# A depthwise convolution of 31 taps on TensorE: banded tables per channel in place of masked taps over 32 channels

**Trace summary.** One profiled execution on the slowest core, in us unless ns is written; L12 is line 12 of the kernel. 1 busy time (PEld: TensorE's weight loads), 2 busy tenths in 40 slices (PEclk: granted clock), 3 DMA queues, 4 the chain that ended last, 5 costly groups with the idle time before them and its releaser, 6 DMA issues.

```text
span 3486.6 us, 69564 instructions; the slowest of 8 cores (3463.6 to 3486.6 us)
## 1 busy us (share of the span) xinstructions
PE 3407.9 (98%) x21298; PEld 1698.9 (49%) x21298; DVE 1792.2 (51%) x3603; ACT 1570.9 (45%) x3003; POOL 228.0 (7%) x422
## 2 busy tenths in 40 slices
PE   6999999999999999999999999999999999999998
PEld 3455544444555555444444555444445555554443
DVE  3326763465555655445523267435655555554555
ACT  4523324565566666333330143245656666652222
POOL 2101110000000000001100011000010000000111
PEclk9999999999999999999999999999999999999999
DMA  7641055568775757754454201555596757666344
GB/s 177 185 103 37 31 106 118 126 133 179 192 174 161 182 154 172 192 141 164 139 139 103 67 31 43 122 105 130 131 211 172 190 152 174 157 161 184 146 164 153
DMA packets 339538, 488.30 MB, mean 140 GB/s; under 512 B 55056, under 2 KB 265200, under 8 KB 336880
## 3 DMA queue, kind: packets, MB, share of 16 engines
q1 hardware_dynamic: 254160, 416.62, 41.2%
q0 software_dynamic: 85024, 67.25, 14.1%
HBM read 416.77 MB, written 134.25 MB: 158 GB/s over the span
## 4 chain that ended last, share of the span: by engine, by line
PE 87%; DMA 5%; DVE 4%; issue 2%; SPq 1%; ACT 1%; DVEq 0%; POOL 0%; ACTq 0%; POOLq 0%
PE ps L816 18%; PE ps L838 15%; PE ps L827 9%; PE ps L830 6%; PE ps L1025 6%; PE ps L801 6%; PE ps L807 4%; PE ps L930 3%; PE ps L804 3%; PE ps L834 3%; PE ps L811 3%; PE ps L981 3%; PE ps L963 2%; DMA sb<-x 2%; PE ps L1001 1%
## 5 line engine op out<-in xcount | busy, mean ns | idle before, releaser
L1097 ACT ACTIVATE sb<-ps 128x512 bf16<-128x512 f32 x832 | 495.7, 598 | 1193.8 <-PE ps L816 514.5
L816 PE MATMUL ps<-sb 128*128 128x512 bf16 x3072 | 726.8, 379 | 0.0
L838 PE MATMUL ps<-sb 128*128 128x512 bf16 x3072 | 699.5, 380 | 3.6 <-DMA sb<-w_in 2.9
L838 PEld LDWEIGHTS ps<-sb 128*128 128x128 bf16 x3072 | 291.5, 98 | 349.4 <-issue 30.9
L816 PEld LDWEIGHTS ps<-sb 128*128 128x128 bf16 x3072 | 295.3, 98 | 335.0 <-issue 1.4
L827 PE MATMUL ps<-sb 128*128 128x512 bf16 x1536 | 395.1, 379 | 8.4 <-DMA sb<-ys_d 8.3
L1423 DVE CUSTOM_DVE_ANT_0 sb<-ps,sb 128x360 f32<-128x360 f32 (+5 forms) x512 | 270.8, 566 | 187.4 <-PE ps L963 186.8
L1199 ACT ACTIVATE sb<-sb 128x360 bf16<-128x360 f32 (+5 forms) x512 | 314.2, 618 | 2.5 <-DVE sb L1423 2.5
L1287 DVE SCALAR_TENSOR_TENSOR sb<-sb,ps 128x512 bf16<-128x512 bf16 x256 | 175.7, 686 | 154.9 <-PE ps L827 150.8
L830 PE MATMUL ps<-sb 128*128 128x512 bf16 x1024 | 241.9, 379 | 0.0
L807 PE MATMUL ps<-sb 128*128 128x512 bf16 x1024 | 233.0, 384 | 8.3 <-DVE sb L1273 5.7
(11 more groups left out here) (115 smaller groups left out, 3869.7 us busy)
## 6 DMA issues: line engine op xcount, KB each, us to landing
sb<-ys_d SPq DMA_DIRECT2D x208, 512.0 KB, 5.3
sb<-x SPq DMA_DIRECT2D x96, 512.0 KB, 4.6
sb<-hc_d SPq DMA_DIRECT2D x64, 540.0 KB, 10.0
ys_d<-sb SPq DMA_DIRECT2D x64, 512.0 KB, 3.4
sb<-w_in POOLq DMA_DIRECT2D x24, 1024.0 KB, 14.0
acc_d<-sb SPq DMA_DIRECT2D x64, 256.0 KB, 3.6
sb<-acc_d SPq DMA_DIRECT2D x16, 1024.0 KB, 6.5
x<-sb SPq DMA_DIRECT2D x32, 512.0 KB, 5.5
```

What stands on the lines that cost most here:

```text
L816: ins = e.matmul(out, lhsT=wl[:, k, p["d_"] * 128:(p["d_"] + 1) * 128], rhs=hT[:, k, cols], start=(k == 0), stop=(k == 7))
L838: ins = e.matmul(out, lhsT=w[:, k, g * 128:(g + 1) * 128], rhs=hT[:, k, cols], start=(k == 0), stop=(k == 7))
L1097: e.activation(out=th[p["th"]], in_=src, func=AF.Tanh, scale=0.5).then_inc(s_za, 1)
```

**Timings so far.**

| | before |
|---|---|
| median of 3 runs | 3486.21 us |
| the profiled execution, its own time | 3488.11 us |
| the profiled execution, span of its slowest core | 3486.6 us |
| PE busy (TensorE matmul) | 3407.9 us, 98% |
| PEld busy (weight load, beside PE) | 1698.9 us, 49% |
| DVE busy (VectorE) | 1792.2 us, 51% |
| ACT busy (ScalarE) | 1570.9 us, 45% |
| DMA | 488.30 MB, mean 140 GB/s |
| chain that ended last | PE 87%, DMA 5%, DVE 4%, issue 2% |
| granted clock of TensorE, each core | 0.995 to 0.998 |

**Computes.**

```python
def conv_module(a, conv_w, conv_b, ln_g, ln_b):
    ga, gb = jnp.split(a, 2, axis=-1)
    h = ga * jax.nn.sigmoid(gb)
    h = lax.conv_general_dilated(
        h, conv_w[:, None, :], window_strides=(1,), padding=[(CONV_PAD, CONV_PAD)],
        dimension_numbers=('NWC', 'WIO', 'NWC'), feature_group_count=BRANCH_WIDTH) + conv_b
    return jax.nn.silu(layer_norm(h, ln_g, ln_b))


def hybrid_layer(...):
    h = rms_norm(x, norm_g)
    z = h @ w_in
    a_val, qkv, c_in, d_in, br_gates, merge_logits = jnp.split(z, IN_SPLITS, axis=-1)
    q, k, v = jnp.split(qkv, 3, axis=-1)
    ...
    y_a = fourier_mixer(a_val)
    y_b = neighborhood_attention(q, k, v, rpb)
    y_c = conv_module(c_in, conv_w, conv_b, conv_ln_g, conv_ln_b)
    y_d = spatial_gating(d_in, sgu_ln_g, sgu_ln_b, sgu_w, sgu_b)
    ys = jnp.stack([y_a, y_b, y_c, y_d], axis=2)
    ys = ys * jax.nn.silu(br_gates.reshape(B, T, N_BRANCH, BRANCH_WIDTH))
    proj = jnp.einsum('btnw,nwd->btnd', ys, w_branch)
    gates = jax.nn.sigmoid(merge_logits.reshape(B, T, N_BRANCH, D_MODEL))
    merged = jnp.sum(gates * proj, axis=2)
    return x + merged @ w_out
```

**Modification.** The input of the convolution is stored with tokens in rows (the GLU groups now take the activations as the stationary operand, as v does) and is loaded back as 43 windows of 126 tokens, one window for each 96 output tokens. ScalarE and VectorE turn each 32 channels of it to "window in the row". For each channel one matmul multiplies a banded table of 127 rows (the taps on 96 diagonals, the bias as a last row against a row of twos) with its 43 windows. The tables are read from DRAM as overlapping rows of one flat array, 32 channels in a load. Eleven channels share a bank; a copy evacuates them to the place of the input, tokens in rows. The LayerNorm's statistics are then bn_stats over 512 channels on VectorE, its scale and shift one activation on ScalarE, and 4 short matmuls a window with a reversed unit matrix turn the result to channels in rows, in chunks of 480 tokens. The gate of the convolution (columns 9) is computed after column group 10 and beside 11, and the attention starts later: its loads come in four portions from 7 groups into the passes on.

```diff
+CW = 96
+CP = CW + 30
+NW = 43
+CT = 506
+TL = 32 * CP + 2
...
+def conv_tables(w, b):
+
+    taps = np.zeros((L, W, CP), np.float32)
+    taps[:, :, CW - 1:] = w.transpose(0, 2, 1)
+    out = np.zeros((L, 2, 128 * CT), np.float32)
+    out[:, 0, :W * CP] = taps.reshape(L, W * CP)
+    out[:, 1, :W * CP] = np.repeat(b, CP, axis=1)
+    return out.reshape(L, 2, 128, CT)
...
+def windows(b):
+
+    return range(5 * b, min(5 * b + 5, NW))
+
+
+def chunk(b):
+
+    return slice(480 * b, min(480 * b + 480, T))
 
...
+        groups = [(c, g, b) for b in range(8) for g in range(4) for c in (7, 8)]
+        groups += [(10, g, b) for b in range(8) for g in range(4)]
+        gates = [(11, g, b) for b in range(8) for g in range(4)]
+        groups += gates[:8]
+        c0 = len(groups)
+        for j in range(50):
+            if j * 18 // 25 == (j + 1) * 18 // 25:
+                groups.append(gates[8 + j - j * 18 // 25])
             else:
-                for b in (2 * (it - 8), 2 * (it - 8) + 1):
-                    groups += [(10, g, b) for g in range(4)]
-            if 3 <= it < 11:
-                groups += [(9, g, it - 3) for g in range(4)]
-        gb0 = len(groups)
+                groups.append((9, j * 18 // 25 % 4, j * 18 // 25 // 4))
+        groups += gates[22:]
+        assert len(set(groups)) == len(groups) == 164
...
         for b in range(8):
-            put(sides, start[b + 2], ("XC", l, b))
+            put(sides, 8 * b + 12, ("XW", l, b))
+        for i in range(3):
+            put(sides, 16 + 4 * i, ("TL", l, i))
+        for i in range(48):
+            j = 74 + (c0 - 74) * i // 48
+            if i == 0:
+                put(sides, 71, ("CC", l, 0))
+                put(sides, 72, ("CC", l, 1))
+            if i % 3 == 0 and i // 3 + 2 < 16:
+                put(sides, j, ("CC", l, i // 3 + 2))
+            put(sides, j, ("CM", l, i))
+            if i % 3 == 2 and i // 3 + 3 < 16:
+                put(sides, j, ("TL", l, i // 3 + 3))
+        for b in range(9):
+            j = c0 + 42 * b // 8
+            nw = len(windows(b))
+            for i, n in enumerate(windows(b)):
+                put(sides, j + i, ("CS", l, b, n))
+                put(sides, j + nw + 1 + i // 2, ("CA", l, b, n))
+            put(sides, j + nw, ("CP", l, b))
             for g in range(4):
-                put(sides, start[b + 3] + 2 + 3 * g, ("CM", l, b, g))
-            s4 = start[b + 4]
-            put(sides, s4 + 1, ("CS", l, b))
-            put(sides, s4 + 3, ("CE", l, b))
-            put(sides, s4 + 5, ("CL", l, b))
-            for g in range(4):
-                put(sides, s4 + 6 + 2 * g, ("CN", l, b, g))
-            for g in range(4):
-                put(sides, s4 + 8 + 2 * g, ("CW", l, b, g))
-            for g in range(4):
-                put(sides, s4 + 10 + 2 * g, ("CG", l, b, g))
-            put(sides, s4 + 17, ("CST", l, b))
+                put(sides, j + nw + 7 + g // 2, ("CT", l, b, g))
+                put(sides, j + nw + 8 + g // 2, ("CW", l, b, g))
+                put(sides, j + nw + 10 + g // 2, ("CG", l, b, g))
+            put(sides, j + nw + 12, ("CST", l, b))
         for j in range(8):
-            i = groups.index((10, 0, j))
-            put(sides, i - 4 if j else start[7], ("YL", l, j))
-        put(sides, groups.index((9, 3, 7)) + 1, ("WP", l, 0))
-        groups += [(11, g, b) for b in range(8) for g in range(4)]
+            put(sides, groups.index((10, 0, j)) - 6, ("YL", l, j))
+        put(sides, groups.index((10, 3, 7)) + 2, ("WP", l, 0))
         m0 = len(groups)
         put(sides, m0, ("WP", l, 1))
...
-        ld = gb0 + 9
-        put(sides, ld, ("AK", l, 0), ("AT", l, 0), ("AQ", l, 0), ("AV", l, 0), ("AT", l, 1), ("AV", l, 1), ("AG", l, 0),
-            ("AQ", l, 1), ("AG", l, 1), ("AT", l, 2), ("AQ", l, 2), ("AG", l, 2), ("AK", l, 1))
+        ld = m0 + 7
+        put(sides, ld, ("AK", l, 0), ("AT", l, 0), ("AQ", l, 0), ("AV", l, 0), ("AG", l, 0))
+        put(sides, ld + 4, ("AT", l, 1), ("AV", l, 1), ("AQ", l, 1), ("AG", l, 1))
+        put(sides, ld + 9, ("AT", l, 2), ("AQ", l, 2), ("AG", l, 2))
+        put(sides, ld + 13, ("AK", l, 1))
         put(sides, ld + 6, ("AZ", l))
...
+    def pe_conv(e, l, i):
+        if i == 0:
+            e.wait_ge(s_mxd, 64 * (l + 1))
             fourier_over(e, l)
-        else:
-            e.wait_ge(s_cx, 2 * (i - 1))
-        for m in range(8):
-            for q in range(4):
-                ins = e.matmul(bank(4 + g % 2)[q * 32:(q + 1) * 32, :], lhsT=Wc[:, 4 * g + q, m, :], rhs=X[b % 2][:, 4 * g + q, 4 * m:4 * m + 512],
-                               start=(m == 0), stop=(m == 7), tile_position=(0, q * 32))
+        if i % 3 == 0:
+            e.wait_ge(s_ccd if i // 3 % 2 else s_cca, l * 8 + i // 6 + 1)
+            e.wait_ge(s_tl[i // 3 % 3], 32 * tile_count(l, i // 3))
+        if i >= 4:
+            evacuated(e, l, i - 4)
+        c, n = conv_batch(i)
+        for j in range(n):
+            o = (11 * (i % 3) + j) * CP
+            ins = e.matmul(bank(4 + i % 4)[:, j * NW:(j + 1) * NW], lhsT=Tt[i // 3 % 3][0:CP + 1, o:o + 128], rhs=Xc[i // 3 % 3][0:CP + 1, 11 * (i % 3) + j, :], start=True, stop=True)
         ins.then_inc(s_cm, 1)
 
-    def pe_conv_stats(e, l, b):
-        e.wait_ge(s_cx, 2 * (l * 32 + 4 * b + 4))
+    def pe_conv_transposes(e, l, b, g):
+        e.wait_ge(s_ap, l * NW + windows(b)[-1] + 1)
         if b:
-            e.wait_ge(s_cd, CDVE["CL", l, b - 1])
-        else:
-            e.wait_ge(s_mxd, 2 * 32 * (l + 1))
-        for g in range(4):
-            e.matmul(bank(6), lhsT=ones512, rhs=cx[b % 2][:, g * 512:(g + 1) * 512], start=(g == 0), stop=(g == 3))
-        for g in range(4):
-            ins = e.matmul(bank(7), lhsT=ones512, rhs=sq[:, g * 512:(g + 1) * 512], start=(g == 0), stop=(g == 3))
-        ins.then_inc(s_cs, 1)
+            e.wait_ge(s_sw, l * 36 + 4 * b + g - 3)
+        nt = chunk(b).stop - chunk(b).start
+        for i, n in enumerate(windows(b)):
+            w = min(CW, nt - CW * i)
+            ins = e.matmul(bank(4 + g)[:, CW * i:CW * i + w], lhsT=X[0:CW, n, g * 128:(g + 1) * 128], rhs=flip[0:CW, 0:w], start=True, stop=True)
+        ins.then_inc(s_tp, 1)
...
+
+        c, n = conv_batch(i)
+        return X[0:CW, :, c:c + n], bank(4 + i % 4)[0:CW, 0:n * NW].rearrange("p (c n) -> p n c", n=NW)
+
+    def conv_turn_ready(e, l, i):
+
+        if i < 3:
+            e.wait_ge(s_x, 16 * 9 * (l + 1))
+            e.wait_ge(s_mxd, 64 * (l + 1))
+        else:
+            e.wait_ge(s_cm, l * 48 + 3 * (i - 3) + 3)
+
+    def act_conv_turn(e, l, i):
+        conv_turn_ready(e, l, i)
+        e.activation(out=Xc[i % 3][0:CP + 1], in_=X[0:CP + 1, :, 32 * i:32 * i + 32].rearrange("p n c -> p c n"), func=AF.Copy).then_inc(s_cca, 1)
+
+    def act_conv_copy(e, l, i):
+        e.wait_ge(s_cm, l * 48 + i + 1)
+        dst, src = conv_copy(l, i)
+        e.activation(out=dst, in_=src, func=AF.Copy, scale=0.5).then_inc(s_cea, 1)
...
+    def act_conv_norm(e, l, b, n):
+        e.wait_ge(s_rp, 4 * (l * 9 + b + 1))
+        e.activation(out=X[0:CW, n, :], in_=X[0:CW, n, :], func=AF.Identity, scale=crs[0:CW, n:n + 1], bias=cnm[0:CW, n:n + 1]).then_inc(s_ap, 1)
...
+    def act_conv_swish(e, l, b, g):
+        k = 4 * b + g
+        nt = chunk(b).stop - chunk(b).start
+        e.wait_ge(s_tp, l * 36 + k + 1)
         e.wait_ge(s_pv, 16 * (l + 1))
...
-            e.wait_ge(s_cd, CDVE["CG", l, b - 1, g + 2])
-        e.activation(out=y5[g % 2], in_=t5[g % 2], func=AF.Silu, scale=pv[:, 4 + g:5 + g], bias=pv[:, 8 + g:9 + g]).then_inc(s_ca, 1)
+        if k >= 4:
+            e.wait_ge(s_cg, l * 36 + k - 3)
+        e.activation(out=y5[k % 4][:, 0:nt], in_=bank(4 + g)[:, 0:nt], func=AF.Silu, scale=pv[:, 4 + g:5 + g], bias=pv[:, 8 + g:9 + g]).then_inc(s_sw, 1)
...
+    def dve_conv_turn(e, l, i):
+        conv_turn_ready(e, l, i)
+        e.tensor_copy(out=Xc[i % 3][0:CP + 1], in_=X[0:CP + 1, :, 32 * i:32 * i + 32].rearrange("p n c -> p c n")).then_inc(s_ccd, 1)
+
+    def dve_conv_copy(e, l, i):
+        e.wait_ge(s_cm, l * 48 + i + 1)
+        dst, src = conv_copy(l, i)
+        e.tensor_scalar(out=dst, in0=src, scalar1=0.5, scalar2=None, op0=ALU.mult).then_inc(s_ced, 1)
+
+    def dve_conv_stats(e, l, n):
+        j = l * NW + n
+        if n == 0:
+            e.wait_ge(s_cea, 24 * (l + 1))
+            e.wait_ge(s_ced, 24 * (l + 1))
+        if j >= 2:
+            e.wait_ge(s_bs, 2 * j - 2)
+        k = 6 * (j % 2)
+        e.bn_stats(out=cst[0:CW, k:k + 6], in_=X[0:CW, n, :]).then_inc(s_bs, 1)
+        e.wait_ge(s_bs, 2 * j + 1)
+        e.bn_aggr(out=cmv[0:CW, n, :], in_=cst[0:CW, k:k + 6]).then_inc(s_bs, 1)
...
     def dve_conv_gate(e, l, b, g):
-        e.wait_ge(s_ca, CACT["CW", l, b, g])
+        k = 4 * b + g
+        nt = chunk(b).stop - chunk(b).start
+        e.wait_ge(s_sw, l * 36 + k + 1)
         e.wait_ge(s_zd, GRP[GC_GROUP[l, b]]["d"])
-        dst = gc[b % 2][:, g * 512:(g + 1) * 512]
```

(110 more changed lines are left out.)

194 lines of the change are left out of this document (67 added, 127 removed).

**Outcome.** The edit hardly moved the run time (+0.25%).

The changed kernel takes 3494.61 us (median of 21 runs), the kernel before 3485.42 us (median of 21). The ratio is 1.0025, interval 1.0014 to 1.0036: a quarter of a per cent slower, where 3425 us were forecast. In some executions of every kernel the cores of a die ran at a lower clock and took longer; medians count these, ratios and profiles do not.

What follows compares the result with a forecast made beforehand. TensorE was taken to bound the kernel where the change acts. From 3486 us, 59 us of its work and about 12 us of waits were subtracted and 10 us of new stalls added: 3425 us, range 3395 to 3465.

Steps and rivals of the forecast that it cites:

- the attention's later start: At the attention's start, TensorE idle 7.7 of 100 us: spread loads may give back some us a layer.
- The work removed: Convolution and statistics on TensorE: 156.8 us removed, 64 us of convolution and 33 us of turning matmuls added, about 59 less.
- about 10 us of new stalls: After the tables: VectorE's 43 bn_stats a layer and the gates, atop the groups' evacuations, add about 10 us in all.
- the strongest way to be slower: Convolution's stretch: table loads at 128 GB/s take 44 us a layer too long, about 3510 us; no separate chance given.
- The waits saved: 5.6 us of waits for the convolution input's load go, plus some at the attention's start; about 12 us in all.
- The denser VectorE: After the tables: 43 bn_stats a layer at about 0.69 us, plus gates and evacuations, within some 100 us.

**Why the prediction was wrong.**

Forecast was 3425 us: 59 us of TensorE's work gone, 12 us of waits saved, 10 us of new stalls. Measured were 3494.61 us. The work fell by more than forecast, but some 90 us were given back where 10 were forecast (core 5: 96.7 us less work, 5.8 us less time), and the slowest core ended 0.25% later. The main cause: TensorE waited for the loads of the new tables, and the attention's later start cost time where it was counted as a gain.

**The work removed: right in kind, too small.** The forecast priced 1,024 matmuls of 43 columns at 63 ns and 344 turning matmuls at 96 ns, after wider or shorter bursts of the kernel before. They took 37 ns (38.3 us) and 63 ns (21.8 us). With the old 156.8 us gone, TensorE lost 96.7 us of work, not 59. A whole pair of weight load and matmul cost 37 ns in bursts of 10 and 11, while a single weight load of this trace lasts 98 ns: they overlap. By the Trainium skill, "TensorE: Matmul & The Clock Gate", section "LDWEIGHTS (loading the stationary operand)", a weight load takes a time set by its columns alone, an estimate of 107 ns for 128 of them. The 98 ns lie near it; but loads of only 32 columns in the kernel before lasted 97 ns, so the recorded length does not follow the columns here.

**The main cause: the step "about 10 us of new stalls" failed.** It counted only VectorE. Two other things ate the gain, and both were run alone.

First, the traffic of the banded tables. Each of 32 loads brings 1 MB for 32 channels, and TensorE's work between two of them is only about 4.5 us (1.9 groups at 1.73 us and 32 matmuls at 37 ns). That asks for an estimate of 226 GB/s for the tables; the stretch's other transfers moved 72 GB/s beside them (4.3 MB in the 60 us from 620 to 680 us), and all that the core moved in these 60 us was 242 GB/s. TensorE waited 34.7 us for tables. With 13 of each layer's 16 tables cut to 8 of 126 rows and all else equal the kernel took 3454.34 us, 1.3% of before or about 45 us less than the changed kernel; with 63 rows 3473.63 us, about 20 us less. The forecast did name this as the strongest way to be slower, but at 128 GB/s, which was what the stretch had asked for before, not what it could get: the core moved 231 to 255 GB/s there. It then left it out of the sum, where a part of it belonged.

These waits cost more than they last, since the clock falls with them. From 620 to 680 us TensorE stood for 13.2 us, and its mean granted clock was 0.91, 0.91 and 0.74. TensorE's timeline there (start, duration, operation, idle before in brackets):

```profile
627.92 1.89 PE L859 MATMUL ps<-sb 128*128 128x512 bf16 x8
633.06 0.56 PE L978 MATMUL ps<-sb 127*128 127x43 bf16 x11 [3.25 <-DMA sb<-tz_d]
633.45 3.18 PE L859 MATMUL ps<-sb 128*128 128x512 bf16 x8
...
642.07 1.89 PE L859 MATMUL ps<-sb 128*128 128x512 bf16 x8
645.95 0.82 PE L978 MATMUL ps<-sb 127*128 127x43 bf16 x22 [1.99 <-DMA sb<-tz_d]
646.60 3.43 PE L859 MATMUL ps<-sb 128*128 128x512 bf16 x8
```

The group behind a wait of 3.25 us takes 3.18 us and the one behind a wait of 1.99 us takes 3.43 us for the same 8 matmuls that elsewhere take 1.89 us: for most of it, this is the 1.2 GHz level in place of 2.4 GHz. The 60 us hold five such groups (2.75 to 3.58 us), 6.7 us more than at full clock. By the Trainium skill, the same page, section "What's actually happening", throttled is the array's default state and activity releases it. The trace agrees: the fall stands behind the longer waits, and in the kernel with the tables cut the clock stayed at 1.00 in these three stretches. Over both layers, from the first stored input of the convolution to the passes (the groups of the branch projections, which follow it), core 5 spent 50.6 us less with the tables cut: 34.3 us less standing, and 16.3 us less busy time for the same number of matmuls.

Second, the attention's later start: the forecast had its sign wrong ("may give back some us a layer now that its loads are spread"). Put alone on the kernel before, it made it slower by 33 us (3524.98 us beside 3489.01 us, ratio 1.0094). At the start of the passes, which have weights and inputs of their own to load, TensorE stood for 11.7 and 14.7 us in the two layers at a clock of 0.92, where it had stood for 7.7 and 0.8 us; and 12.6 us of standing came new in the middle of the passes, among the attention's steps, which are now closer together. With the loads left in their old place and only the steps later it was still 21 us slower, so the steps are the larger part and the loads the smaller. Why the passes' start stands with the loads out of the way is not shown. In the changed kernel the passes of both layers took 39.0 us longer than before, of which only some 7 us a layer can be attention work that moved there: by as much the stretch ahead of them shrank when the attention alone was moved.

**The waits saved did not come.** The forecast let 5.6 us of waits for the convolution's input go. In their place TensorE waited 5.8 us for the first turning copy on ScalarE, which itself waited for the input's load. The rest of the 12 us was to come from the attention, which lost time instead.

**The denser VectorE: right in kind, near in size.** The forecast's size for bn_stats was right (0.682 us). Between the convolution's first stored input and the passes TensorE's waits for VectorE's evacuations grew from 6.5 to 20.0 us, where 10 us of new stalls were forecast. Behind the tables TensorE stood for 10.5 and 11.1 us, mostly for them. With the statistics cut to 64 of 512 channels, the waits for evacuations on core 0 fell from 17.7 to 12.9 us, so most of it is the groups' own evacuations, gates and copies in a row.

**The sum.** On core 5, both layers, from the convolution's first stored input to the merge, on the assumption that the attention's move costs the new kernel what it cost the old one. The new convolution without its table traffic takes 76.0 us out (96.7 us less work, less what TensorE stands for in its place), more than the 55 us that the forecast has for it with its stalls. The tables put 39.0 us back: 50.6 us in their own stretch, less 11.6 us by which the passes took longer with the tables cut, since they then began earlier and waited longer for their inputs. The attention's move puts 31.3 us back: 46.2 us in the passes, less 14.9 us ahead of them. In all 5.7 us less; this core's span fell by 5.8 us (3486.6 to 3480.8 us). The forecast had the last two terms at nothing and at a small gain.

Why the slowest core grew while the mean stayed is not settled. The cores' spans lie 42 us apart in the profile instead of 23, and 38 us on average over 16 executions against 22 over 11 of the kernel before. With the attention alone moved on the old kernel they lie 23 us apart, with the tables cut 31 us (3 executions each). So the attention's move is not the reason, and the tables are perhaps a part.

**What to carry to other kernels.**

- Work taken off the bounding engine is worth its time only if what feeds its replacement fits into the shorter stretch: divide the new bytes, together with the stretch's other transfers, by the new time, and compare with the highest rate that the trace shows at a full DMA share, not with the mean rate that the old code asked for. Put the answer into the sum and not only into the rival.
- Price a wait of TensorE with the clock that falls behind it: here 34.3 us of standing came with 16.3 us of slower matmuls.
- When a rearrangement makes a stage end later, run that displacement alone on the old kernel. Here it alone was worth 33 of 3489 us, a third of the work removed.

**What the runs showed of the hardware.**

- Bursts of 10 or 11 matmuls of 127x128 weights and 43 columns ran at 37 ns each, weight loads included; bursts of 64 columns at 63 ns (46.1 us for 736).
- A single weight load was recorded with 97 ns for 32 columns and 98 ns for 128.
- The same copy of 127x1376 bf16, strided in and packed out, took 1355 ns on VectorE and 2557 ns on ScalarE.
- bn_stats over 512 elements took 682 ns from bf16 (96 partitions) and 691 ns from f32 (128 partitions) in the kernel before: the narrower type bought next to nothing. Over 64 elements of bf16 it took 216 ns.
- With the tables' loads issued by GpSimd (rows of 8 KB, 10.8 of the 15.1 MB moved), a core moved 243 to 260 GB/s for 60 us, with its DMA share at 1.02 to 1.06. By the Trainium skill, "DMA: Bandwidth & Descriptors", section "Specifications", a core's part of the HBM bandwidth is about 358 GB/s. No stretch of 20 us or more read here came near it; with the engines busy throughout, the measured rate is what this kernel could plan with.
